# Finer steps in the last expert quad, the first output projection and the norms of a two-layer hybrid trunk

**Trace summary.** How to read it: one execution, slowest core, us unless ns; L and a number is a source line. 1 busy time by engine, 2 the same in 40 slices (tenths; PEclk the granted TensorE clock), 3 DMA queues, 4 the chain that set the end, 5 groups by cost and what they waited for, 6 DMA issues and landing times.

```text
span 712.6 us, 13454 instructions
## 1 busy us (share of the span) xinstructions
PE 604.2 (85%) x5881; PEld 434.8 (61%) x5881; DVE 303.0 (43%) x701; ACT 189.8 (27%) x274; POOL 97.2 (14%) x69
## 2 busy tenths in 40 slices
PE   7999998999997696866799989999999788766954
PEld 6999996874554253443398877888655345343531
DVE  3611277572352415720279989766711111010104
ACT  4545365522200000003353123766000000000004
POOL 4786600000000000240000066000000000000000
PEclk9999999999998899989999999999999998989989
DMA  9979464899999999999992752679799999999992
GB/s 280 335 225 397 175 240 175 289 376 424 419 422 420 421 418 419 422 420 414 366 293 90 278 224 65 244 302 383 301 420 421 420 420 420 420 421 420 421 402 103
DMA packets 71384, 240.96 MB, mean 338 GB/s; under 512 B 15612, under 2 KB 40216, under 8 KB 47768
## 3 DMA queue, kind: packets, MB, share of 16 engines
q1 hardware_dynamic: 70312, 238.44, 85.6%
q10 hardware_dynamic: 1008, 1.59, 0.6%
HBM read 238.96 MB, written 1.05 MB: 337 GB/s over the span
## 4 chain that ended last, share of the span: by engine, by line
PE 40%; SPq 25%; DVE 16%; DMA 11%; issue 3%; ACT 3%; POOL 1%; DVEq 0%; POOLq 0%; ACTq 0%
SPq L541 25%; PE pair L2026 9%; PE pair L1851 6%; PE pair L1772 4%; DMA ring<-in_moe_w_up_dram 4%; DMA arena<-in_moe_w_up_dram 4%; DMA ring<-in_moe_w_gate_dram 4%; PE pair L1872 3%; PE pair L1837 3%; PE pair L1883 2%; PE bank L1772 2%; PE pair L1740 2%; DVE XN L1619 1%; PE pair L2188 1%; PE bank L2164 1%
## 5 line engine op out<-in xcount | busy, mean ns | idle before, releaser
L1851 PE MATMUL pair<-ring,arena 128*32 128x256 f32 x1392 | 139.6, 429 | 40.0 <-DMA ring<-in_moe_w_up_dram 17.1
L1851 PEld LDWEIGHTS pair<-ring,arena 128*32 128x32 f32 x1392 | 72.0, 123 | 77.4 <-issue 60.7
L1371 DVE TENSOR_TENSOR arena<-arena,pair 128x256 f32<-128x256 f32 x16 | 6.7, 421 | 234.7 <-PE pair L1851 234.6
L1851 PE MATMUL pair<-arena 128*32 128x256 f32 x304 | 74.5, 462 | 7.4 <-DMA ring<-in_moe_w_up_dram 6.3
L759 ACT ACTIVATE arena<-pair 128x512 f32<-128x512 f32 x16 | 9.6, 597 | 217.6 <-PE pair L1872 217.6
L1872 PE MATMUL pair<-ring,arena 128*32 128x512 f32 x328 | 60.2, 600 | 5.7 <-DVE arena L1376 2.8
L1837 PEld LDWEIGHTS pair<-arena,XN 128*128 128x128 f32 x512 | 58.4, 192 | 6.9 <-issue 5.8
L1837 PE MATMUL pair<-arena,XN 128*128 128x128 f32 x512 | 61.4, 278 | 1.0 <-DVE arena L1345 1.0
L2026 PE MATMUL pair<-hi_parts 128*128 128x256 f32 x208 | 60.1, 289 | 1.2 <-DVE ring_lo L1060 1.2
L644 POOL TENSOR_TENSOR ring_lo<-ring,hi_parts 128x1024 fp32r<-128x1024 f32 x23 | 57.0, 2490 | 26.5 <-ACT hi_parts L826 26.2
L826 ACT ACTIVATE hi_parts<-ring 128x1024 fp32r<-128x1024 f32 x42 | 43.4, 1054 | 27.8 <-PE pair L2026 17.6
(11 more groups left out here) (480 smaller groups left out, 1219.3 us busy)
## 6 DMA issues: line engine op xcount, KB each, us to landing
ring<-in_moe_w_gate_dram SPq DMA_DIRECT2D x48, 1024.0 KB, 22.4
ring<-in_moe_w_up_dram SPq DMA_DIRECT2D x39, 1024.0 KB, 26.0
ring<-in_moe_w_down_dram SPq DMA_DIRECT2D x36, 1024.0 KB, 26.1
ring<-in_ab_w_in_dram SPq DMA_DIRECT2D x14, 1024.0 KB, 11.4
arena<-in_moe_w_down_dram SPq DMA_DIRECT2D x11, 1024.0 KB, 19.0
arena<-in_moe_w_up_dram SPq DMA_DIRECT2D x11, 1024.0 KB, 23.6
ring<-in_cd_w_in_dram SPq DMA_DIRECT2D x10, 1024.0 KB, 12.6
arena<-in_moe_w_gate_dram SPq DMA_DIRECT2D x8, 1024.0 KB, 26.6
```

Of the source, the lines that this page charges most:

```text
L1851: ins = mm((up_ps if k else gate_ps)[cols_of[r], :], XG[:, c, cols_of[r]], w[:, c, :], start=c == 0, stop=c == KC - 1)
```

**Timings so far.**

| what | before |
|---|---|
| median of 3 runs | 712.59 us |
| profiled execution | 714.43 us, span 712.6 us |
| PE busy / PEld busy | 604.2 us (85%) / 434.8 us (61%) |
| DVE / ACT / POOL busy | 303.0 / 189.8 / 97.2 us |
| DMA | 240.96 MB, mean 338 GB/s |
| chain that ended last | PE 40%, SPq 25%, DVE 16%, DMA 11%, issue 3%, ACT 3% |

**Reference program.**

```python
for layer in range(DEPTH):                      # DEPTH = 2, x is (1, 256, 1024) f32
    hn = rmsnorm(h, norm_mix[layer])
    mix = mixer_ab(hn, ...) if layer % 2 == 0 else mixer_cd(hn, ...)
    h = h + mix
    h = h + hier_moe(rmsnorm(h, norm_ffn[layer]), ...)
return rmsnorm(h, norm_final)

# mixer_ab: proj = xn @ w_in; hm = gated mLSTM heads (512 wide); yc = gb * causal_dwconv(gc * xin, conv_w)
#           return jnp.concatenate([hm, yc], axis=-1) @ w_out
# hier_moe, all 32 experts, top 2 in the top group of 4:
for e in range(MOE_EXPERTS):
    hid = jax.nn.silu(xf @ w_gate[e]) * (xf @ w_up[e])
    y = y + combine[:, e:e + 1] * (hid @ w_down[e])
```

**Modification.** The last quad's up product runs experts 0 and 1 first and then 2 and 3, each pair waiting only for its own weights. Its second down half stands ahead of the left combine, and ScalarE's copy of the right half of Y ahead of the left squares. Norms 0 and 2 scale an identity block by 1/rms and multiply H by it instead of scaling all of H and transposing. The first norm on ScalarE waits for the first eight GpSimd steps instead of `consts`. In layer 0's output projection the convolution half is split and awaited in two parts, and the head transposes move ahead of the second row block of their step.

```diff
--- before.py
+++ after.py
@@ -757,10 +757,10 @@
                     sc.activation(SG, gate_ps, ACT.Silu).then_inc(sems.of("silu"), 1)
                     act.wait_ge(*sems.count("down0", at))
                     sc.activation(Y[:, 0:512], bank[0][:, :], ACT.Copy).then_inc(sems.of("y"), 1)
+                    wait_down()
+                    sc.activation(Y[:, 512:1024], bank[1][:, :], ACT.Copy).then_inc(sems.of("y"), 1)
                     if last:
                         left_squares(layer)
-                    wait_down()
-                    sc.activation(Y[:, 512:1024], bank[1][:, :], ACT.Copy).then_inc(sems.of("y"), 1)
 
                 for i in range(NQ):
                     (_, _, g_n, g_done), (_, _, d_n, d_done) = [experts_of[layer][i][k][QE - 1] for k in (0, 2)]
@@ -803,7 +803,7 @@
                 sc.activation(s5[:, 6, :], s5[:, 1, :], ACT.Tanh, scale=0.5).then_inc(s5_act, 1)
 
 
-            act.wait_ge(consts, 1)
+            act.wait_ge(pool_step, 8)
             norm(0)
             for k, w in ((1, norm_ffn[0]), (2, norm_mix[1]), (3, norm_ffn[1])):
                 act.dma_start(NW[:, k, :], w.rearrange("(p c) -> p c", p=P)).then_inc(small_in, 16)
@@ -837,8 +837,8 @@
                     split_hi(2 * n + 1)
                 if n == 13:
                     split_hi(OUT0)
-                    act.wait_ge(conv_ready, NH)
-                    mix_hi(MT0, MT_hi, NH, 2 * NH)
+                    act.wait_ge(conv_ready, 2)
+                    mix_hi(MT0, MT_hi, NH, NH + 2)
                 if n == 12:
                     for j in range(NH):
                         act.wait_ge(x_used, j // 2 + 1)
@@ -878,7 +878,10 @@
                         act.wait_ge(arg_ready, h + 1)
                         sc.activation(DEC[:, h], DEC[:, h], ACT.Exp).then_inc(decay_ready, 1)
 
-            for q in range(OUT0 + 1, OUT0 + 4):
+            split_hi(OUT0 + 1)
+            act.wait_ge(conv_ready, NH)
+            mix_hi(MT0, MT_hi, NH + 2, 2 * NH)
+            for q in range(OUT0 + 2, OUT0 + 5):
                 split_hi(q)
             for b in range(NB):
                 act.wait_ge(hT_psum, b + 1)
@@ -886,7 +889,7 @@
                               ACT.Copy).then_inc(mt_ready, 1)
             act.wait_ge(mt_ready, NB)
             mix_hi(MT0, MT_hi, 0, NH)
-            for q in range(OUT0 + 4, OUT1):
+            for q in range(OUT0 + 5, OUT1):
                 split_hi(q)
             norm(1)
             moe(0)
@@ -1008,7 +1011,7 @@
                         v.reciprocal(rinv[:, j:j + 1], rms[:, j:j + 1]).then_inc(rinv_ready, 1)
                         continue
                     d.then(v.reciprocal(rinv[:, j:j + 1], rms[:, j:j + 1]))
-                    v.tensor_scalar(XN[:, b, :], H[:, b, :], rinv[:, j:j + 1], None, ALU.mult).then_inc(xn_ready, 1)
+                    v.tensor_scalar(XN[:, b, 0:P], ident[:, :], rinv[:, j:j + 1], None, ALU.mult).then_inc(xn_ready, 1)
 
             def norm_columns(k):
                 if k == 0:
@@ -1526,17 +1529,20 @@
                                                   scalar=PT[:, 48 + 4 * k + j:49 + 4 * k + j], in1=GC[:, j, :],
                                                   op0=ALU.mult, op1=ALU.add))
                 v.tensor_tensor(MT0[:, NH + j, :], GC[:, j, :], GB[:, j, :], ALU.mult).then_inc(conv_ready, 1)
-            split_lo(OUT0)
-            mix_part(1, MT0, MT_hi, MT0_lo, NH, 2 * NH)
+                if j == 2:
+                    split_lo(OUT0)
+                    mix_part(1, MT0, MT_hi, MT0_lo, NH, NH + 2)
             split_lo(OUT0 + 1)
+            mix_part(2, MT0, MT_hi, MT0_lo, NH + 2, 2 * NH)
             split_lo(OUT0 + 2)
             dve.wait_ge(copied0, 12)
             dve.wait_ge(small_in, 4 * 16)
             gate_weight(SO)
             head_scale(0, HN, SO)
             split_lo(OUT0 + 3)
-            mix_part(2, MT0, MT_hi, MT0_lo, 0, NH)
-            for q in range(OUT0 + 4, OUT1):
+            split_lo(OUT0 + 4)
+            mix_part(3, MT0, MT_hi, MT0_lo, 0, NH)
+            for q in range(OUT0 + 5, OUT1):
                 split_lo(q)
             d.then(v.memset(LT, 0.0))
             add_out(0, *outs0[-1][1:])
@@ -1678,7 +1684,7 @@
             def o_wait(b):
 
                 if b == 1:
-                    mix_part(3, MT1, MT1_hi, MT1_lo, 0, NH)
+                    mix_part(4, MT1, MT1_hi, MT1_lo, 0, NH)
                 dve.wait_ge(o_ready, b + 1)
 
             head_squares(HN1, SQ1, o_wait)
@@ -1691,7 +1697,7 @@
             gate_weight(SO1)
             head_gate(HN1, SO1)
             split_lo(OUT1 + 3)
-            mix_part(4, MT1, MT1_hi, MT1_lo, NH, 2 * NH)
+            mix_part(5, MT1, MT1_hi, MT1_lo, NH, 2 * NH)
             for q in range(OUT1 + 4, len(split)):
                 split_lo(q)
             d.then(v.memset(LT, 0.0))
@@ -1718,10 +1724,14 @@
                         pe.wait_ge(h_ready, 2 * (k - 1) + b + 1)
                     else:
                         pe.wait_ge(xn_ready, 2 * k + b + 1)
-                    xc = (H if k in (1, 3) else XN)[:, b, :].rearrange("p (q c) -> p c q", c=KC)
+                    xc = H[:, b, :].rearrange("p (q c) -> p c q", c=KC)
                     for g in range(2):
                         for c in range(4):
-                            ins = tp(bank[2 * b + g][:, c * P:(c + 1) * P], xc[:, 4 * g + c, :], ident[:, :])
+                            to = bank[2 * b + g][:, c * P:(c + 1) * P]
+                            if k in (1, 3):
+                                ins = tp(to, xc[:, 4 * g + c, :], ident[:, :])
+                            else:
+                                ins = mm(to, xc[:, 4 * g + c, :], XN[:, b, 0:P], start=True, stop=True)
                         ins.then_inc(xt_psum, 1)
 
             def unit(s, use):
@@ -1778,10 +1788,10 @@
                     for b in ((0,) if stop else range(NB)):
                         for n in range(2):
                             ins = products(b, n, k)
+                        if k == b == 0 and between:
+                            between()
                     if not stop:
                         ins.then_inc(half_used if k == 0 else done[s], 1)
-                    if k == 0 and between:
-                        between()
                 if stop:
                     ins.then_inc(out_psum, 1)
                     for n in range(2):
@@ -1839,19 +1849,20 @@
                         if c % 4 == 3:
                             ins.then_inc(sems.of("xg_psum"), 1)
 
-                def gate_or_up(k, sems, at, weights, wait_loaded, finish):
-
-                    for r in range(QE):
-                        wait_loaded(k, r)
-                    for c in range(KC):
-                        if k == 0 and c % 4 == 0:
-                            pe.wait_ge(*sems.count("xg", at, c // 4))
-                        for r in range(QE):
-                            w = weights[k][r].rearrange("p (c n) -> p c n", c=KC)
-                            ins = mm((up_ps if k else gate_ps)[cols_of[r], :], XG[:, c, cols_of[r]], w[:, c, :],
-                                     start=c == 0, stop=c == KC - 1)
-                            if c == KC - 1:
-                                finish(ins, k, r)
+                def gate_or_up(k, sems, at, weights, wait_loaded, finish, groups=(range(QE),)):
+
+                    for together in groups:
+                        for r in together:
+                            wait_loaded(k, r)
+                        for c in range(KC):
+                            if k == 0 and c % 4 == 0:
+                                pe.wait_ge(*sems.count("xg", at, c // 4))
+                            for r in together:
+                                w = weights[k][r].rearrange("p (c n) -> p c n", c=KC)
+                                ins = mm((up_ps if k else gate_ps)[cols_of[r], :], XG[:, c, cols_of[r]], w[:, c, :],
+                                         start=c == 0, stop=c == KC - 1)
+                                if c == KC - 1:
+                                    finish(ins, k, r)
 
                 def transposes(sems, at):
 
@@ -1906,11 +1917,11 @@
                     pe.wait_ge(*main.count("ht", at))
                     pe.wait_ge(left_in, 16 * QE * (layer + 1))
                     down_half(0, main, weights, finish)
-                    pe.wait_ge(*main.count("q", at))
-                    combine_half(0, main, at, False, True, signal)
                     for r in range(QE):
                         wait_loaded(2, r)
                     down_half(1, main, weights, finish)
+                    pe.wait_ge(*main.count("q", at))
+                    combine_half(0, main, at, False, True, signal)
                     combine_half(1, main, at, False, True, signal)
 
                 def prepare(i):
@@ -1947,7 +1958,8 @@
                     wait_loaded = lambda k, r: pe.wait_ge(plan[k][r][1], 16 * plan[k][r][2])
                     finish = lambda ins, k, r: ins.then_inc(plan[k][r][3], 1)
```

(13 more changed lines are left out.)

**Estimate beforehand.** Bounds: TensorE's feed in layer 0's output projection, the serial chain after each expert stage's last weights, and the norms. 2.9 + 2.1 + 1.5 - 1.0 + 0.3 = 5.8 us, so 712.6 becomes 706.8 us, range 703.8 to 710.6.

**After the run.** Slower: a run takes 2.1% more time than it did.

The kernel got slower: 728.32 us (median of 4 runs, 725.84 to 730.7) against 713.4 us for the kernel before (4 runs, 712.2 to 715.3). The ratio is 1.0206, 95% interval 1.0164 to 1.0249, so 14.9 us more where 5.8 us less were forecast. The two profiled executions have spans of 712.6 us and 724.7 us, 12.1 us apart.

What follows compares the result with a forecast made beforehand.

Steps and rivals of the forecast that it cites:

- the norms' matmuls: Norms 0 and 2: 16 matmuls (32 records, 3.85 us) replace 16 transposes (2.06 us); 1.0 us net cost at norm 2.
- the new order in the last quads: End of each expert stage: both down halves back to back, right Y copy before left squares; saves 2.1 us last layer, 1.5 layer 0.
- push against: End of expert stages, on ScalarE: left squares then compete with the right ones; counted within the 2.1 and 1.5 us saved.
- the earliest start that it gave the right half: Last layer's right down half: can't start much before 698.4 us, as the last transfers thin out only between 698 and 700.
- The finer output projection: Layer 0's output projection: split convolution half and earlier head transposes remove waits of 1.7 and 1.5 us, less some rest: 2.9 us.
- The pairs in the up product: Last quad's up product: first pair runs in the wait for the last weights, but ends at the same down weights; no gain.
- The first norm's earlier start: Norm 0: the earlier start pays for the costlier matmuls and leaves 0.3 us of gain.
- The way named for a slower ending: Whole kernel: stream absorbs early gains, second down half waits with left combine behind, norm matmuls cost more; near 714 us, slower 0.04.
- a weight stream that absorbs the gains: Stages between: paced by the weight stream, which absorbs the early gains; part of the slower case near 714 us, slower 0.04.

**Why the prediction was wrong.**

The forecast was 706.8 us; 728.32 us were measured, against 713.4 us before. Two causes, of about the same size, outweigh the gains: the norms' matmuls read their weights with a stride, and the new order in the last quads puts work behind the last weights that had run unseen beside other steps.

The first is the norm. The forecast had 16 f32 matmuls at 3.85 us in place of 16 transposes at 2.06 us, net 1.0 us at norm 2, and 0.3 us of gain at norm 0. This term of the sum failed. The 3.85 us came from the experts' gather, whose weight operand is a contiguous 128x128 block; the norm's is every eighth element of a row of H. With that stride one weight load of a matmul took 336 ns instead of 192 ns, and the 16 matmuls 7.63 us at norm 0 and 7.92 us at norm 2. The kernel before with matmuls on contiguous blocks in the same place took 3.82 and 3.84 us for the 16, so it is the stride, and not the matmul, that the sum had left out. The Trainium skill says in Advanced Engine Details and Errata, section SBUF Cachelines, that SBUF lines are 16 bytes long and that an access to another line each time is slower; a step of 8 f32 does just that, and the matmul's 336 ns agree. The transposes agree too, at a smaller price: 192 ns a load with the same step, 140 ns for the contiguous blocks of the heads. The Trainium skill's page Perfetto Trace Analysis, section Transposes, says to do a logical transpose as a transpose and not as a standard matmul; the runs agree: 1.94 to 2.06 us against 3.8 at best. At norm 2 the loss was 5.2 us on the path. At norm 0 the first projection began 5.4 us later, and part of that was the clock: it read 0.50 from 16 to 18 us, right after the norm's matmuls, and the gate product's 16 records took 5.33 us instead of 3.64 us. With only the pairs of the up product taken out, which leaves this stretch as it was, the clock stayed at 1.00 there and the 16 records took 3.64 us; so this part of the loss comes in some executions, and what decides it is open. With the norms alone put back the changed kernel took 719.18 us, 9.1 us less.

The second is the order in the last quads. The forecast gave 2.1 us of gain in the last layer and 1.5 us in layer 0, on the ground that both down halves now run back to back and the right copy of Y no longer waits for the left squares. Both grounds failed. The right down half did not follow the left one: TensorE waited 3.3 us (layer 1) and 3.5 us (layer 0) for the last weights. And the squares had hardly held the copy. In the kernel before the right down half itself ended at 703.06 us and the squares at 703.23 us:

```profile
702.47 0.59 PE L1872 MATMUL pair<-ring,arena 128*32 128x512 f32 x1
...
702.94 0.29 ACT L725 ACTIVATE rms<-stat,cst 128x1 f32<-128x1 f32 x1
703.27 0.60 ACT L763 ACTIVATE arena<-pair 128x512 f32<-128x512 f32 x1
704.01 1.28 ACT L684 ACT_TABLE_LOAD   x1
```

So the old order hid ScalarE's work: the left squares ran beside the right down half, and the load of the square root's table beside the right combine, which starts at 703.92 us. Only the left combine was done before the right down half began. In the kernel with the old order and the pairs, 6.05 us pass from the last landing to the norm, with none of the three on the chain. In the changed kernel all three are on it, one behind the other: 9.42 us in layer 1 and 11.21 us in layer 0. The squares and the 1.28 us table load on ScalarE are the larger part, 2.1 us and 2.35 us where ScalarE's order alone was changed; the left combine is about 1.1 us in each layer (1.07 us in the chain); and in layer 0 TensorE ran the right down half at half clock, 3.51 us instead of 1.92 us. The forecast said that the squares would "push against" each other, and had no term for the table load, which now stands in the open. From 698.4 us, the earliest start that it gave the right half, 9.42 us would end at 707.8 us, later than the 707.08 us of the kernel before. The Trainium skill gives about 1283 ns for a table load (ScalarE: Activation LUTs, What ACT_TABLE_LOAD costs); the trace has 1.28 us. With the order alone put back the changed kernel took 719.51 us, 8.8 us less. That is more than the 5.7 us that the ends lost against the kernel before (4.0 and 1.7 us); the pairs in the up product, which stay in this kernel, are the likely difference. TensorE's new order was never run without ScalarE's, so its share, the left combine and the clock, is read from the traces alone.

The finer output projection was forecast at 2.9 us and gave 2.5 us: the two waits of 1.7 and 1.5 us became one of 0.7 us, and with norms and order both put back the projection ended at 133.12 us instead of 135.54 us. This step was right, a little oversized, and its gain seems to have passed on: norm 2 began 3.3 us earlier in that kernel (352.49 instead of 355.77 us), of single executions that can lie 1.7 us apart by themselves.

The pairs in the up product were given nothing of their own. Under the new order the trace of layer 0 shows just that: with the four experts together the last down weights landed at the same time, and the idle time only stood elsewhere. The times leave it open whether the pairs even cost something there: 724.96 us (723.93 to 729.29) without them against 728.32 us (725.84 to 730.7) with them. Under the old order they probably help. With norms and order put back TensorE waited up to 0.7 us for the down weights in layer 0, where it had waited for none before, and the final norm came 5.1 us earlier while the middle of layer 1 was 3.3 us earlier. This was not run by itself.

The first norm's earlier start was worth nothing. With the norms as they were it began scaling at 6.04 us instead of 7.17 us, but VectorE's split of XT then stood behind a small copy that waited for its transfer, and at 64.9 us both kernels stood at the same place (64.88 and 64.99 us).

The way named for a slower ending had three parts and ended near 714 us. Two of them happened, at a far higher price: the second down half waited for its weights with the left combine behind it, and the norm matmuls cost more than counted. The third, a weight stream that absorbs the gains, did not: with the two bad parts taken out the kernel ran in 708.69 us, ratio 0.9931 (0.9914 to 0.9947). A part of a loss was absorbed, though: of the 5.4 us at norm 0, 3.9 us were left at 79 us. The 708.69 us also show that 19.6 us of the changed kernel hang on these two parts.

**What to carry to other kernels.**

Take the price of a matmul from a row whose weight operand has the same access pattern, not only the same shape, and leave a transpose a transpose when the block is strided. When a stage ends with the landing of its last weights, count what stands behind that landing on every engine, table loads included: work that runs in a wait or beside another engine's step costs nothing there, and its full time once the chain has to pass through it. Moving a product earlier against a transfer that does not move only moves the idle time, and the clock can fall in it.

**What the runs showed of the hardware.**

- A 128x128 f32 weight load with a step of 8 elements took 336 ns (313 to 340) for a matmul and 192 ns (186 to 207) for a transpose; contiguous, it took 192 ns for a matmul and 140 ns (138 to 140) for a transpose. The slow form does not follow the clock: at norm 2 the 32 records took 7.92 us where the clock read 0.50 for most of the time (the change) and 7.89 us where it read 1.00 (the change with the last quads' old order). The norm's 16 strided transposes do follow it: 2.05 us at 1.00, and 3.68 us at 0.50 in the change with the old norms.
- An f32 transpose of a 128x128 block leaves one record and takes 0.12 us in a row of 16 with a step of 8 elements and 0.11 us in a row of 8 if it is contiguous; an f32 matmul of the same shape leaves two, 0.24 us in all if its weights are contiguous and 0.48 us at that stride.
- In the change the clock fell to 0.50 by 16 us though TensorE had run without a gap from 1.2 to 14.6 us, the second half of it on those slow matmuls. In the kernel with only the pairs taken out, with the same instructions up to there, it stayed at 1.00.
- An idle time of TensorE ahead of the last down half was followed by either clock. In the change, 3.5 us of it in layer 0 were followed by 0.50 and a half of 3.51 us, and 3.3 us in layer 1 by 1.00 and a half of 1.92 us. This does not account for the scatter between runs: the kernel with contiguous matmuls, in which TensorE never waited for the last down weights, went from 715.24 to 722.25 us.
